# Stick-breaking attention: cumulative sums as f32r products of a high and a low part, moved to later places, and the first gated outputs turned earlier

### Which function is being tuned?

```python
def stick_breaking_attention(q, k, v):          # 8 heads of 128, 256 tokens, query blocks of 128
    z = einsum('bhqd,bhkd->bhqk', q_blk, k[:kend]) * scale
    valid = s_idx < t_idx
    log_beta = log_sigmoid(z)
    log_1m = where(valid, log_sigmoid(-z), 0.0)
    later = cumsum(log_1m, axis=3, reverse=True) - log_1m
    att = where(valid, exp(log_beta + later), 0.0)
    return einsum('bhqk,bhkd->bhqd', att, v)
...
proj = einsum('btd,dc->btc', rmsnorm(x, ln_mix_pre), w_in)
o_sb = rmsnorm(stick_breaking_attention(...), sb_out_gain)
o_dn = rmsnorm(gated_delta_rule(...), dn_out_gain) * silu(dn_z)
h = x + rmsnorm(concat([o_sb, o_dn]) @ w_out, ln_mix_post)
y = h + rmsnorm(conv_ffn(rmsnorm(h, ln_ffn_pre)), ln_ffn_post)
```

### What does the change do?

Three things change. First, the softplus of a head, once masked, is copied by ScalarE to f32r (`sp_high`) and VectorE subtracts that copy to give `sp_low`, in the place of the softplus itself. The constants are copied once to f32r (`signs`). The cumulative sums become four f32r products a head, of 384, 384, 128 and 128 columns, in the place of three f32 products of 256, 128 and 128 columns. Second, these products move four places later in the first batch (184 to 188) and three later in the second (209 to 212); the value products and turns of the first batch stay, those of the second move by three (214 to 217, 219 to 222). Third, the first gated outputs are scaled at place 213 and turned at 215, between the sums and the value products of the second batch, and no longer at 217 and 221, behind the batch.

```diff
--- before.py
+++ after.py
@@ -82,7 +82,7 @@
 PLACE["dexp", 0], PLACE["dexp", 1] = 40, 96
 PLACE["osq"] = 111
 SB_PLACE = 174
-for _r, (_s, _c, _a, _o) in enumerate(((174, 10, 19, 24), (200, 9, 14, 19))):
+for _r, (_s, _c, _a, _o) in enumerate(((174, 14, 19, 24), (200, 12, 17, 22))):
     for _i in range(BH):
         PLACE["z", BH * _r + _i] = _s + _i // 2
         PLACE["sp", BH * _r + _i] = _s + 2 + _i
@@ -91,8 +91,8 @@
         PLACE["ot", BH * _r + _i] = _s + _o + _i // 2
     PLACE["ln", _r] = _s + 4
     PLACE["norm", _r] = _s + _a + 2
-PLACE["zmix", 0] = 217
-PLACE["zturn", 0] = 221
+PLACE["zmix", 0] = 213
+PLACE["zturn", 0] = 215
 
 
 def hybrid_block_kernel(nc, x, x_tok, wts, w_ba, pre_gains, post_gains, head_gains, dn_conv, dn_gate, ffn_cw, ffn_cb,
@@ -235,6 +235,9 @@
         AT = [spb[:, i, 384:768] for i in range(4)]
         SO_TOK = [spb[:, i, 768:1024] for i in range(4)]
         ZB = [ps[4], ps[5], ps[6], ps[7]]
+        sp_low = nc.alloc_sbuf_tensor_at("sp_low", [P, BH, 1024], f32r, offset=base + 4 * a0)
+        sp_high = nc.alloc_sbuf_tensor_at("sp_high", [P, BH, 384], f32r, offset=base + 4 * 24 * T)
+        signs = nc.alloc_sbuf_tensor_at("signs", [P, 2, P], f32r, offset=base + 4 * (24 * T + BH * 384))
 
         def flat(v):
             return v.rearrange("p u n -> p (u n)")
@@ -714,6 +717,11 @@
                 act_e.wait_ge(s("sb_e"), h + 1)
                 nc.scalar.activation(SP[h % BH], SP[h % BH], ACT.Ln, bias=1.0).then_inc(s("ln_ready"), 1)
 
+            def sp_split(h):
+                follow(PLACE["c", h] - 3)
+                act_e.wait_ge(s("sp_mask"), h + 1)
+                nc.scalar.activation(sp_high[:, h % BH, :], SP[h % BH], ACT.Copy).then_inc(s("sp_hi"), 1)
+
             def sb_att(h):
                 act_e.wait_ge(s("c_mm"), h + 1)
                 if h >= BH:
@@ -746,9 +754,18 @@
                 follow(PLACE["ln", r])
                 for h in heads:
                     sb_ln(h)
+                if r == 0:
+                    act_e.wait_ge(s("tri_ready"), 1)
+                    nc.scalar.activation(signs[:, :, :], checker[:, 0:2, :], ACT.Copy).then_inc(s("signs_ready"), 1)
+                for h in heads:
+                    sp_split(h)
                 for h in heads:
                     follow(PLACE["c", h] + 1)
                     sb_att(h)
+                if r:
+                    follow(PLACE["zturn", 0] + 1)
+                    for g in range(2):
+                        z_hi(0, g)
                 for h in heads:
                     follow(PLACE["av", h] + 1)
                     sb_square(h)
@@ -757,9 +774,6 @@
                 nc.scalar.activation(col[:, SO, block_n(r)], col[:, SO, block_n(r)], ACT.Sqrt).then_inc(s("so_root"), 1)
                 for h in heads:
                     sb_hi(h)
-            follow(PLACE["zturn", 0] + 1)
-            for g in range(2):
-                z_hi(0, g)
             act_e.wait_ge(s("av_mm"), HEADS)
             act_e.dma_start(out_gain, post_gains[0, :, :]).then_inc(s("out_gain_in"), 16)
             follow(16 * IN_GROUPS)
@@ -1171,6 +1185,12 @@
                 V.scalar_tensor_tensor(SP[h % BH], ZB[h % BH][:, 0:384], 0.0, SP[h % BH], ALU.max, ALU.add
                                        ).then_inc(s("sp_ready"), 1)
 
+            def sp_rest(h):
+                follow(PLACE["c", h] - 2)
+                dve.wait_ge(s("sp_hi"), h + 1)
+                V.tensor_tensor(sp_low[:, h % BH, 0:384], SP[h % BH], sp_high[:, h % BH, :].bitcast(f32), ALU.subtract
+                                ).then_inc(s("sp_lo"), 1)
+
             def z_mix(b):
 
                 dve.wait_ge(s("z_gain"), 2 * b + 2)
@@ -1194,6 +1214,14 @@
                 bn = block_n(r)
                 for h in heads:
                     sb_softplus(h)
+                for h in heads:
+                    sp_rest(h)
+                if r:
+                    follow(PLACE["zmix", 0])
+                    z_mix(0)
+                    for g in range(2):
+                        follow(PLACE["zturn", 0] + 1 + g)
+                        z_lo(0, g)
                 follow(PLACE["norm", r])
                 dve.wait_ge(s("so_sq"), BH * (r + 1))
                 step(V.tensor_scalar(col[:, SO, bn], col[:, SO, bn], 1.0 / P, EPS, ALU.mult, ALU.add))
@@ -1206,17 +1234,11 @@
                         ins = V.scalar_tensor_tensor(SO_TOK[h % BH][:, js], ZB[h % BH][:, js], c_(SO, 2 * h + j),
                                                      hgains[:, 0, :], ALU.mult, ALU.mult)
                     ins.then_inc(s("so_tok"), 1)
-                if r:
-                    follow(PLACE["zmix", 0])
-                    z_mix(0)
                 for h in heads:
                     follow(PLACE["ot", h] + 1)
                     dve.wait_ge(s("sb_hi"), h + 1)
                     V.tensor_tensor(mix[:, 4 + h, 1, :], ZB[h % BH][:, T:2 * T], mix[:, 4 + h, 0, :].bitcast(f32),
                                     ALU.subtract).then_inc(s("sb_lo"), 1)
-            for g in range(2):
-                follow(PLACE["zturn", 0] + 1 + g)
-                z_lo(0, g)
             follow(16 * IN_GROUPS)
 
             UG = IN_GROUPS + OUT_GROUPS
@@ -1642,11 +1664,13 @@
             def sb_c(h):
 
                 follow(PLACE["c", h])
-                zb, sp_ = ZB[h % BH], SP[h % BH]
-                pe.wait_ge(s("sp_mask"), h + 1)
-                M(zb[:, 0:T], tri, sp_[:, 0:T], start=False, stop=False, skip_group_check=True)
-                M(zb[:, P:T], neg1, sp_[:, T:T + P], start=False, stop=False, skip_group_check=True)
-                M(zb[:, T:T + P], tri, sp_[:, T:T + P], start=False, stop=True, skip_group_check=True
+                zb, hi, lo = ZB[h % BH], sp_high[:, h % BH, :], sp_low[:, h % BH, 0:384]
+                pe.wait_ge(s("signs_ready"), 1)
+                pe.wait_ge(s("sp_lo"), h + 1)
+                M(zb[:, 0:384], signs[:, 0, :], hi, start=False, stop=False, skip_group_check=True)
+                M(zb[:, 0:384], signs[:, 0, :], lo, start=False, stop=False, skip_group_check=True)
+                M(zb[:, P:T], signs[:, 1, :], hi[:, T:T + P], start=False, stop=False, skip_group_check=True)
+                M(zb[:, P:T], signs[:, 1, :], lo[:, T:T + P], start=False, stop=True, skip_group_check=True
                   ).then_inc(s("c_mm"), 1)
 
             def sb_av(h):
@@ -1683,17 +1707,17 @@
                 heads = range(BH * r, BH * r + BH)
                 for h in heads:
                     sb_z(h)
-                pe.wait_ge(s("tri_ready"), 1)
                 for h in heads:
                     sb_c(h)
+                if r:
+                    follow(PLACE["zturn", 0])
+                    pe.wait_ge(s("tok_evac"), 6)
+                    for g in range(2):
+                        z_turn(0, g)
                 for h in heads:
                     sb_av(h)
                 for h in heads:
                     sb_ot(h)
-            follow(PLACE["zturn", 0])
-            pe.wait_ge(s("tok_evac"), 6)
-            for g in range(2):
-                z_turn(0, g)
             follow(16 * IN_GROUPS)
 
             def out_piece(c, k, second_tile=None):
```

### What did one profiled run look like?

How to read it: one execution, slowest core, us unless ns; L and a number is a source line. 1 busy time by engine, 2 the same in 40 slices (tenths; PEclk the granted TensorE clock), 3 DMA queues, 4 the chain that set the end, 5 groups by cost and what they waited for, 6 DMA issues and landing times.

```text
span 1214.9 us, 19846 instructions
## 1 busy us (share of the span) xinstructions
PE 1204.2 (99%) x6499; PEld 1031.8 (85%) x6499; DVE 888.8 (73%) x1683; ACT 727.0 (60%) x1408; POOL 196.7 (16%) x241
## 2 busy tenths in 40 slices
PE   9999999999999999999999999999999999999997
PEld 6888898888888888888888888888888888888886
DVE  5899987874457556888888888888788875555554
ACT  7777566546786455756655665665665554454542
POOL 1130121110231000131231232232222210000000
PEclk9999999999999999999999999999999999999999
DMA  9746435443445553555545455455555565555541
GB/s 362 278 178 222 174 139 185 181 141 137 174 139 189 193 207 113 201 200 186 201 173 206 174 175 205 176 195 182 200 181 183 195 242 185 196 197 186 205 174 70
DMA packets 34885, 227.79 MB, mean 188 GB/s; under 512 B 5504, under 2 KB 5904, under 8 KB 8208
## 3 DMA queue, kind: packets, MB, share of 16 engines
q1 hardware_dynamic: 33536, 224.48, 51.5%
q10 hardware_dynamic: 1296, 2.61, 0.6%
HBM read 224.91 MB, written 2.17 MB: 187 GB/s over the span
## 4 chain that ended last, share of the span: by engine, by line
PE 96%; DMA 2%; DVE 1%; ACT 0%; SPq 0%; issue 0%; DVEq 0%; ACTq 0%
PE bank L1431 37%; PE bank L1435 19%; PE bank L1459 11%; PE bank L1461 11%; PE bank L1460 11%; DMA arena<-in_x_tok 2%; PE bank L1562 1%; PE bank L1712 1%; PE bank L1710 1%; PE bank L1711 1%; PE bank L1538 1%; PE bank L1556 0%; PE bank L1546 0%; DVE w_lo L931 0%; PE bank L1773 0%
## 5 line engine op out<-in xcount | busy, mean ns | idle before, releaser
L931 DVE TENSOR_TENSOR w_lo<-raw,w_hi 128x512 fp32r<-128x512 f32 x816 | 567.4, 718 | 229.4 <-ACT w_hi L484 227.1
L484 ACT ACTIVATE w_hi<-raw 128x512 fp32r<-128x512 f32 x816 | 502.2, 629 | 358.5 <-PE bank L1431 185.8
L1431 PE MATMUL bank<-xhl,w_hi 128*128 128x512 f32 x2028 | 649.3, 397 | 0.9 <-DVE w_lo L931 0.6
L1435 PEld LDWEIGHTS bank<-xhl,w_lo 128*128 128x128 f32 x2028 | 381.1, 188 | 88.1
L1435 PE MATMUL bank<-xhl,w_lo 128*128 128x256 f32 x2028 | 398.8, 278 | 0.0
L1431 PEld LDWEIGHTS bank<-xhl,w_hi 128*128 128x128 f32 x2028 | 312.6, 189 | 2.0 <-DVE w_lo L931 1.4
L1459 PE MATMUL bank<-w_hi,ffn_act 128*128 128x512 f32 x336 | 130.7, 389 | 0.0
L1460 PE MATMUL bank<-w_lo,ffn_act 128*128 128x512 f32 x336 | 130.7, 389 | 0.0
L1461 PE MATMUL bank<-w_hi,ffn_act 128*128 128x512 f32 x336 | 130.7, 389 | 0.0
L454 POOL TENSOR_TENSOR arena<-arena,token_scale 128x256 f32<-128x256 f32 x88 | 78.7, 909 | 299.0 <-DVE arena L936 191.4
L1349 DVE SCALAR_TENSOR_TENSOR arena<-arena,fcw 128x256 f32<-128x256 f32 x176 | 85.3, 485 | 25.2 <-DVE arena L1349 4.2
(11 more groups left out here) (253 smaller groups left out, 953.9 us busy)
## 6 DMA issues: line engine op xcount, KB each, us to landing
raw<-in_wts SPq DMA_DIRECT2D x203, 1024.0 KB, 4.8
xfeat<-in_x SPq DMA_DIRECT2D x4, 512.0 KB, 9.7
arena<-in_x_tok SPq DMA_DIRECT2D x1, 2048.0 KB, 20.2
xfeat<-in_x_tok SPq DMA_DIRECT2D x1, 2048.0 KB, 9.1
out_y<-xfeat SPq DMA_DIRECT2D x8, 256.0 KB, 2.0
arena<-gate_rows SPq DMA_DIRECT2D x1, 1024.0 KB, 4.4
arena<-base_rows SPq DMA_DIRECT2D x4, 256.0 KB
arena<-in_post_gains ACTq DMA_DIRECT2D x1, 1024.0 KB, 4.6
```

Source lines behind the costliest of these rows:

```text
L484: nc.scalar.activation(w_hi[:, i % RING, :], raw[:, slot, quarter * PIECE:(quarter + 1) * PIECE], ACT.Copy).then_inc(hi_ready, 1)
L931: V.tensor_tensor(w_lo[:, i % RING, :], raw[:, slot, quarter * PIECE:(quarter + 1) * PIECE], w_hi[:, i % RING, :].bitcast(f32), ALU.subtra ...
L1431: return M(ps[j][:, :], w_hi[:, r % RING, kk * P:(kk + 1) * P], xhl[:, k, :, :].rearrange("p a t -> p (a t)"), start=(k == 0), stop=(k == ...
L1435: return M(ps[j][:, 0:T], w_lo[:, r % RING, kk * P:(kk + 1) * P], xhl[:, CHUNK_K * q + kk, 0, :], start=False, stop=False, skip_group_chec ...
```

### How long did it take before?

| what | value |
|---|---|
| time, median of 3 runs | 1216.47 us (1216.41 to 1216.53) |
| profiled execution's own time | 1216.62 us |
| span in the trace | 1214.9 us |
| TensorE (PE) busy | 1204.2 us, 99% |
| VectorE (DVE) busy | 888.8 us, 73% |
| ScalarE (ACT) busy | 727.0 us, 60% |
| GpSimd (POOL) busy | 196.7 us, 16% |
| share of PE in the chain that ended last | 96% |
| mean granted TensorE clock | 0.998 |
| HBM | 187 GB/s over the span |

### What did the forecast say?

The prediction took TensorE to bound the kernel; 0.34 plus 0.17 to 0.23 us a head against 0.87 saves 2.4 to 2.9 us over eight heads, giving 1213.8 us, range 1213.0 to 1215.0.

### Did it help?

About level: a run takes 0.18% more time than it did.

The changed kernel took 1218.39 us (median of 20 runs, 1217.37 to 1221.74) against 1216.54 us for the kernel before: ratio 1.0018, 95% interval 1.0012 to 1.0025. It is slower, where 2.7 us less were forecast. The profiled execution took 1217.98 us (span 1216.2 us), 1.4 us more than that of before (1216.62), and belongs to the shorter half of the runs.

The account below looks back on a forecast made before the run.

Parts of the forecast that it names:

- TensorE bounds the stage, so what is taken from it shortens the kernel: Through the stage TensorE's instructions follow without idle time, so work removed there shortens the kernel unless a new wait eats it.
- A head's sums fall from 0.87 to 0.51 to 0.57 us, 2.4 to 2.9 us in all: Cumulative sums on TensorE: f32r products save 0.30 to 0.36 us a head, times eight heads 2.4 to 2.9 us.
- the up-projection's first pieces: Narrow f32r products there take 0.115 us each, more than columns alone; two of 128 columns were put at 0.17 to 0.23.
- A wait of up to half a microsecond for the second batch's low part: Second batch: products come near 359.0, first two heads' copies and subtractions end at 358 to 359.5, so such wait possible.
- The forecast's end of 358 to 359.5 us: Second batch: when the first two heads' copies and subtractions, behind weight splits, were expected to end.
- The first batch has over a microsecond left: First batch's copies and subtractions, like the second batch's other heads, were to finish over a microsecond before their products.
- The slower case that was named, weight splits so late that the ring runs dry: Second batch: copies and gated turns delay splits, some 4 us of waits against 2.6 saved, near 1218 us; slower chance 0.04.

### Why the forecast of a faster kernel was wrong

**The main cause.** The f32r sums do save 2.3 to 2.4 us of TensorE. That is lost again, because the subtraction they depend on meets a GpSimd product in the second batch. TensorE then stands still for 2.1 us, and in one profile goes on at half its clock for some 3.4 us, which costs 1.5 us more. A load that the moved places delayed costs the rest. With that product cut to one column and the load issued early, the kernel took 1214.60 us, 2.0 below the kernel before; with the load early alone 1217.75, with the product cut alone 1216.18, as changed 1218.39. The meeting of subtraction and product is thus worth 3.2 us beside an early load (1217.75 less 1214.60), which is 1.7 us of wait (2.11 less 0.39) and, as most runs with the load early were of the slowed kind, the 1.5 us of the fallen clock; beside the late load the medians give 2.2. The late load is worth 0.6 to 1.6 us by the medians. Between the profiled executions with the load late and with it early, both at full clock in this stage, it cost 1.4 us (1217.98 against 1216.63). The one with the load early stood at the time of the kernel before (1216.62): the wait of 2.1 us by itself takes back nearly all that the products save. When the whole product was only moved behind the subtractions, with the load early, the kernel took 1215.68 us, so it is the meeting that costs and not the product.

**TensorE bounds the stage, so what is taken from it shortens the kernel: right.** With the load early and the product cut, the saving came through (2.0 us), and nothing later gave it back.

**A head's sums fall from 0.87 to 0.51 to 0.57 us, 2.4 to 2.9 us in all: right, at the low end.** Heads were measured at 0.51 to 0.60 us. The stretches of the sums became 2.3 us shorter, and 2.0 us of net gain plus 0.39 us of wait left over make 2.4. The narrow f32r products did cost more than their columns (0.45 us a head), as the up-projection's first pieces had suggested.

**A wait of up to half a microsecond for the second batch's low part: the step that failed.** The order of the chain, and its times where nothing disturbs it, were right: without GpSimd's product the wait was 0.39 us. The durations were wrong. The forecast's end of 358 to 359.5 us leaves no room for a slower VectorE, though its own rows put a GpSimd product of 2.95 us at just that time. In the changed kernel it ran from 356.58 to 359.57, a weight split took 1.34 us instead of 0.69, two subtractions 2.09 instead of 1.01, and TensorE waited 2.11 us. When the whole product was held until the subtractions were done, the wait fell to 0.39 us again. The kernel before had shown the sign. Its GpSimd product ran from 357.72 to 360.67, and a split that began in that time took 1.09 us; the one behind it, beside the masks that follow the exponentials, took 0.85:

```profile
360.12 1.09 DVE L931 TENSOR_TENSOR w_lo<-raw,w_hi 128x512 fp32r<-128x512 f32 x1 [1.84 <-ACT w_hi L484]
362.07 0.85 DVE L931 TENSOR_TENSOR w_lo<-raw,w_hi 128x512 fp32r<-128x512 f32 x1 [0.85 <-ACT w_hi L484]
```

TensorE did not wait for either, since up to eight pieces of weights lie ready, while nothing is ready ahead of a low part.

The Trainium skill, page "SBUF — State Buffer", section "Who interferes with whom", says that a VectorE instruction with two SBUF inputs contends with a GpSimd instruction that reads SBUF. The 1.34 against 0.69 us agree for GpSimd's products. Beside its softplus masks (352.33 to 356.6 us) the splits stayed at 0.68 us, but the masks themselves took 0.29 to 0.83 us there, so the delay may have fallen on them; no run separates that.

**The first batch has over a microsecond left: too generous, without harm.** Its first two subtractions ended near 316.3 and 316.7 us, and the heads' products started at 316.51 and 317.03 without a wait, some 0.3 us later.

**Nothing was said of the load of the output gains: the second step that was missed.** It stands in ScalarE's program behind the high parts of the last heads, and moving those by three places moved its issue from 379.55 to 383.68 us. VectorE may not split a weight of the output projection before it has landed. It stood idle 4.05 us, scaled the last gated outputs late, and TensorE waited 1.37 us for their turn. Issued behind the squares of the second batch (374.76 us), the load cost nothing. Put late into the kernel before, it made the median 0.5 us longer, which its interval does not tell from no change: there it landed 0.9 us sooner, and the wait was 0.35 us.

**Nothing was said of TensorE's clock: the third.** With the load early, the runs fell into two groups. A profile of the upper one shows the same wait of 2.11 us and then a granted clock of 0.50 until about 364.2 us. The four heads' sums and the piece between them took 5.26 us instead of 3.72, 1.5 us more. The mean granted clock over a run points the same way: 0.999 in the four shorter runs, 0.997 or 0.998 in the seven longer ones. Both versions with the load early and without the meeting ran in one group, within 0.5 us. The Trainium skill, page "TensorE: Matmul & The Clock Gate", section "What's actually happening", names two levels of this clock, 1.2 and 2.4 GHz; the rows agree, with 0.50 and 1.00.

**The slower case that was named, weight splits so late that the ring runs dry: not what happened.** The time it named, near 1218 us, came by other waits. TensorE waited for a low part of the softplus and for a turn; no wait for a weight's low part grew, 0.4 us after as against 0.6 before.

**Still open.** No profile was taken of the changed kernel's longest runs (1219 to 1221.7 us). Their mean granted clock is on record: 0.996 or 0.997 in the eight runs from 1218.99 us up, 0.998 or 0.999 in the other twelve. So a fallen clock goes with them, though nothing shows at which wait it fell. A fallen clock after the first wait, a longer load and perhaps a fallen clock after the second would add up to them; the first is shown with the load early, the others are only argued. Cutting the product alone left two of eleven runs near 1218.3, and with the load early as well there were none in eleven, so the late load may make upper runs too; neither of the two was profiled.

### What carries over to other kernels?

When an instruction moves from a stage with a deep buffer onto a path with none, read its duration from rows in which the other engines do what they will do then: here 0.55 us became 1.6 under a GpSimd product. When places move, follow everything that stands behind them in each engine's program, loads included; a load has a deadline that no matmul shows. A wait of two microseconds on TensorE can cost more than itself, so look at the granted clock behind it in several runs.

### What did the runs show of the hardware?

- VectorE's subtraction of two SBUF operands (128x384) took 0.55 us, and up to 1.62 us while GpSimd multiplied 128x512 elements in SBUF; a 128x512 split went from 0.69 to 1.34 us. While GpSimd masked the softplus in 128x128 blocks the splits stayed at 0.68 us, and the masks took 0.29 to 0.83 us; beside the later masks one split of the kernel before took 0.85 us.
- After one and the same wait of 2.11 us TensorE's granted clock stayed at 1.00 in one run and fell to 0.50 in another, for about 3.4 us; f32r products of 512 columns then started 0.43 us apart instead of 0.23. With the load early, 8 of 12 runs were of the longer kind by their times; one of these eight was profiled.
- The 1 MB load of gains, beside the stream of weights, landed 4.6 to 5.9 us after its issue over these profiles.
